# A two-layer hybrid attention step: prompt product tiles in eighths, a third raw weight buffer, and the first item's value rows copied on chip

## What was changed

Prompt-phase product tokens become eighths (three matmuls); FILL counts eighths and gives some to items 2 to 5 that went to items 1, 12 to 14 and 15. The raw weight buffer has three slots. The first item's new value rows are copied by ScalarE from the product tile in PSUM; the other items' are loaded as before. To make room, `co_st` and `pt_new` lie in `osc`, so the copy into `pt_new` waits for the stores of the item before; two constants shrink or go, and the stick-breaking mask of the output becomes two VectorE instructions in place of one.

```diff
+RAW = 3
-MASKS = 3 * P + DEC_SEQ
+MASKS = DEC_SEQ
...
-FILL = {("scores", 0, 0): 1, ("scores", 1, 0): 2, ("slice_t", 1, 0, 0): 1, ("scores", 8, 0): 1,
-        ("prob_t", 9, 1, 0): 1, ("prob_t", 10, 1, 0): 1, ("prob_t", 11, 1, 0): 1, ("prob_t", 12, 1, 0): 2,
-        ("prob_t", 13, 1, 0): 2, ("prob_t", 14, 1, 0): 2, ("prob_t", 15, 0, 0): 1, ("values", 15): 1}
+FILL = {("scores", 0, 0): 2, ("scores", 1, 0): 2, ("scores", 2, 0): 2, ("scores", 3, 0): 2, ("scores", 4, 0): 1,
+        ("scores", 5, 0): 1, ("slice_t", 1, 0, 0): 2, ("scores", 8, 0): 2,
+        ("prob_t", 9, 1, 0): 2, ("prob_t", 10, 1, 0): 2, ("prob_t", 11, 1, 0): 2, ("prob_t", 12, 1, 0): 3,
+        ("prob_t", 13, 1, 0): 3, ("prob_t", 14, 1, 0): 3, ("prob_t", 15, 0, 0): 2, ("values", 15): 1}
...
-        if n + 2 < NBLK * WP:
-            at(pos + 0.02, "load_w", n + 2)
+        if n + RAW < NBLK * WP:
+            at(pos + 0.02, "load_w", n + RAW)
...
-            at(19.35, "load_vn", 0)
...
-    late = [token for pos, _, token in plan if pos >= TILES_ALONE]
+    late = []
+    for pos, _, token in plan:
+        if pos >= TILES_ALONE:
+            late += [(*token, kk) for kk in range(2)] if token[0] == "mm" else [token]
...
-        w_raw = sbuf("A_w_raw", [P, 2, 2 * BLK])
+        w_raw = sbuf("A_w_raw", [P, RAW, 2 * BLK])
-        pt_new = sbuf("A_pt_new", [DEC_SEQ, P])
-        co_st = sbuf("A_co_st", [HD, P])
+        co_st, pt_new = osc[0:HD, :], osc[0:DEC_SEQ, :]
...
                         if n == 0:
-                            load_w(0)
-                            load_w(1)
+                            for r in range(RAW):
+                                load_w(r)
...
                     elif kind == "load_w":
-                        sp.wait_ge(S["w_lo_done"], n - 1)
+                        sp.wait_ge(S["w_lo_done"], n - RAW + 1)
...
-                        if n % DEC_BATCH == 0:
+                        if n in (1, DEC_BATCH):
                             first = ORDER.index("v_" + which) * NT
                             sp.wait_ge(stored[first % 2], 16 * (first // 2 + 1))
-                        if n:
-                            sp.wait_ge(S["pv_done"], (n - 1) * PVR + 1)
+                        sp.wait_ge(S["pv_done"], (n - 1) * PVR + 1)
                         sp.dma_start(v_new, dram["v_" + which][l, rows, :]).then_inc(S["vn_in"], 16)
...
-                        for kk in range(2):
+                        for kk in parts:
...
                         if r == 0:
-                            pe.wait_ge(S["vn_in"], 16 * (n + 1))
+                            if n == 0:
+                                pe.wait_ge(S["v_first"], 1)
+                            else:
+                                pe.wait_ge(S["vn_in"], 16 * n)
...
                             gate, out = blk >= 6, blk not in (6, 7)
+                            if n == ORDER.index("v_da") * NT:
+
+                                nc.scalar.activation(v_new, acc[0:DEC_SEQ, acc_bank(n), :], ACT.Copy).then_inc(S["v_first"], 1)
...
                         if r == 0:
                             if n:
-                                act.wait_ge(S["pv_done"], (n - 1) * PVR + 1)
+                                act.wait_ge(S["co_stored"], 16 * NC * n)
                             nc.scalar.activation(pt_new[:, :], tr[0:DEC_SEQ, 0:P], ACT.Copy).then_inc(S["round_free"], 1)
...
-                            ins = nc.vector.tensor_tensor(osc[:, :], ov[:, 0:P], own[:, :], ALU.mult)
+                            for u in range(2):
+                                cols = slice(u * HD, (u + 1) * HD)
+                                ins = nc.vector.tensor_scalar(osc[:, cols], ov[:, cols], const["map_sel"][:, u:u + 1], None, ALU.mult)
...
                         dve.wait_ge(S["sel_done"], n + 1)
-                        if n:
-                            dve.wait_ge(S["co_stored"], 16 * NC * n)
```

More of the change, by code:

```diff
@@ L222, in mix_plan @@
         for step in steps:
-            quarters = FILL.get(step[:4] if step[0] in ("slice_t", "prob_t") else step, 0)
-            while late and (quarters or late[0][0] != "mm"):
+            eighths = FILL.get(step[:4] if step[0] in ("slice_t", "prob_t") else step, 0)
+            while late and (eighths or late[0][0] != "mm"):
                 token = late.pop(0)
-                quarters -= token[0] == "mm"
+                eighths -= token[0] == "mm"
                 early.append(token)
@@ L250, in phase_mix @@
     with scope:
-        names = ["x_in0", "x_in1", "consts_in", "nw_in", "w_raw0", "w_raw1", "hn_ready", "sq_done", "var_ready",
+        names = ["x_in0", "x_in1", "consts_in", "nw_in", "w_raw0", "w_raw1", "w_raw2", "hn_ready", "sq_done", "var_ready",
                  "sd_ready", "ht_tr", "ht_hi", "ht_lo", "w_hi_done", "w_lo_done", "w_used", "mm_done", "free0", "free1",
@@ L255, in phase_mix @@
                  "turned", "round_free", "probs_ready", "new_masked", "functions_done", "scanned",
-                 "vn_in", "pv_done", "osc_ready", "sel_done", "c_o_ready", "co_stored",
+                 "vn_in", "v_first", "pv_done", "osc_ready", "sel_done", "c_o_ready", "co_stored",
                  "p_surv_set", "p_turned", "p_f_a", "p_f_v", "p_raw_ready", "p_masked", "p_qk_done", "p_max_ready", "p_s_free",
@@ L310, in phase_mix @@
         ov = psum("A_ov", [P, BLK])
-        ident, nlam, lam_c, own, pair_sum, lam_row = (const[k] for k in ("ident", "nlam", "lam_c", "own", "pair_sum", "lam_row"))
-        mask_new = const["masks"][:, 3 * P:MASKS]
-        x_sems, w_sems = [S["x_in0"], S["x_in1"]], [S["w_raw0"], S["w_raw1"]]
+        ident, nlam, lam_c, pair_sum, lam_row = (const[k] for k in ("ident", "nlam", "lam_c", "pair_sum", "lam_row"))
+        mask_new = const["masks"][:, :]
+        x_sems, w_sems = [S["x_in0"], S["x_in1"]], [S[f"w_raw{s}"] for s in range(RAW)]
         k_sems, v_sems = const["cached"][l][0:NPIECE], const["cached"][l][NPIECE:]
@@ L360, in load_w @@
                 def load_w(n):
-                    sp.dma_start(w_raw[:, n % 2, :], dram["w_in"][l, n // WP, n % WP]).then_inc(w_sems[n % 2], 16)
+                    sp.dma_start(w_raw[:, n % RAW, :], dram["w_in"][l, n // WP, n % WP]).then_inc(w_sems[n % RAW], 16)
                 def load_slice(h, dst, src, sem):
@@ L387, in prompt @@
                         if (h, n) == (1, 0):
-                            sp.wait_ge(S["vn_in"], 16 * ITEMS_S)
+                            sp.wait_ge(S["vn_in"], 16 * (ITEMS_S - 1))
                         sp.dma_start(dst[qb * P:(qb + 1) * P, cols], o_st[:, n % 4, :]).then_inc(S[f"p_ost{n % 4}"], 16)
@@ L534, in _ @@
                     elif kind == "mm":
-                        p = token[2]
+                        p, parts = token[2], token[3:] or (0, 1)
                         blk, i = n // NT, n % NT
@@ L541, in _ @@
                             pe.wait_ge(S["w_lo_done"], blk * WP + p + 1)
-                        if p == 0 and n > TILES_ALONE:
+                        if p == 0 and n > TILES_ALONE and 0 in parts:
                             pe.wait_ge(free[(n - 1) % 2], (n - 1) // 2 + 1)
@@ L553, in _ @@
                                                         start=(k == 0 and j == 0), stop=(k == KC - 1 and j == 2))
-                        if i == NT - 1 and p < WP - 1:
+                        if 1 not in parts:
+                            pass
+                        elif i == NT - 1 and p < WP - 1:
                             last.then_inc(S["w_used"], 1)
@@ L689, in _ @@
                     elif kind == "split":
-                        act.wait_ge(w_sems[n % 2], 16 * (n // 2 + 1))
+                        act.wait_ge(w_sems[n % RAW], 16 * (n // RAW + 1))
                         if n >= WSLOTS:
@@ L697, in _ @@
                                 act.wait_ge(S["mm_done"], (blk + 1) * NT)
-                        nc.scalar.activation(w_hi[:, n % WSLOTS, :], w_raw[:, n % 2, :], ACT.Copy).then_inc(S["w_hi_done"], 1)
+                        nc.scalar.activation(w_hi[:, n % WSLOTS, :], w_raw[:, n % RAW, :], ACT.Copy).then_inc(S["w_hi_done"], 1)
                     elif kind == "evac":
@@ L912, in _ @@
                         dve.wait_ge(S["w_hi_done"], n + 1)
-                        nc.vector.tensor_tensor(w_lo[:, n % WSLOTS, :], w_raw[:, n % 2, :], w_hi[:, n % WSLOTS, :].bitcast(F32),
+                        nc.vector.tensor_tensor(w_lo[:, n % WSLOTS, :], w_raw[:, n % RAW, :], w_hi[:, n % WSLOTS, :].bitcast(F32),
                                                 ALU.subtract).then_inc(S["w_lo_done"], 1)
@@ L1356, in build @@
         const = {"ident": sbuf("ident", [P, P]), "masks": sbuf("masks", [P, MASKS]),
-                 "own": sbuf("own", [P, P]), "pair_sum": sbuf("pair_sum", [P, HEAD_DIM]),
+                 "pair_sum": sbuf("pair_sum", [P, HEAD_DIM]),
                  "map_sel": sbuf("map_sel", [P, 2])}
@@ L1394, in shape_constants @@
         "c_ident": f(q == k),
```

(4 more changed lines are left out.)

## What the kernel has to compute

```python
def mixer_layer(x, q_pos, past, norm_w, w_in, lam_qk, subln_w, w_proj_da, w_proj_sb, w_out, lam_init):
    h = rms_norm(x, norm_w)
    u = h @ w_in                       # 1024 x 6144
    qd, kd, vd, gd, qs, ks, vs, gs, ga, gb = jnp.split(u, IN_SPLITS, axis=-1)
    ...                                # rotary on qd, kd; cached rows before kd, vd, ks, vs for the samples
    o_da = diff_attn_block(...)        # 4 heads: softmax(q1 k1) - lam * softmax(q2 k2), times v
    o_sb = sb_attn_block(...)          # 8 heads: stick-breaking weights, times v
    y_da = (rms_norm(o_da, subln_w) * (1.0 - lam_init)).reshape(b, t, DA_WIDTH) * jax.nn.silu(gd)
    y_sb = o_sb.reshape(b, t, SB_WIDTH) * jax.nn.silu(gs)
    merged = jax.nn.sigmoid(ga) * (y_da @ w_proj_da) + jax.nn.sigmoid(gb) * (y_sb @ w_proj_sb)
    return x + merged @ w_out, (kd, vd, ks, vs)
```

## Baseline

| what | value |
|---|---|
| time, median of 3 | 2952.77 us (2947.43 to 2954.59) |
| profiled execution | 2952.31 us, span 2950.5 us |
| TensorE matmul busy | 2682.6 us (91%) |
| VectorE busy | 1593.2 us (54%) |
| ScalarE busy | 898.5 us (30%) |
| mean granted clock | 0.951 |
| products L552, start to start | 0.23 us |
| DMA issue to landing, new value rows | 1.5/1.6/9.3 us (min/median/max) |
| gates stored from A_stage, median | 2.1 us |

### Its profile

The page is one execution under the profiler, slowest core; times in us unless marked ns, Lnnn a source line. Parts: engine busy times, 40 slices in busy tenths (PEclk is TensorE's granted clock), DMA queues, the critical chain, the costliest instruction groups (busy, mean ns, idle before and its releaser), DMA issues. The chain is left out here.

```text
span 2950.5 us, 50496 instructions
## 1 busy us (share of the span) xinstructions
PE 2682.6 (91%) x21040; PEld 2052.4 (70%) x21040; DVE 1593.2 (54%) x2127; ACT 898.5 (30%) x1633; POOL 235.9 (8%) x516
## 2 busy tenths in 40 slices
PE   6989999999999899789969899999999998996998
PEld 5766777767666666568757667777676666765787
DVE  5634445535376676554356344455353766665553
ACT  3122223222354444321031222232223444443211
POOL 0011111001010011000000011110100100110000
PEclk9999999999999899889979999999999999997999
DMA  4377887767412111443243778877674121114442
GB/s 154 140 283 278 306 310 270 276 220 281 159 44 62 48 44 44 147 143 128 93 153 138 285 282 309 299 280 266 221 286 153 43 64 46 46 41 147 153 140 79
DMA packets 214458, 505.85 MB, mean 171 GB/s; under 512 B 39904, under 2 KB 110688, under 8 KB 181472
## 3 DMA queue, kind: packets, MB, share of 16 engines
q1 hardware_dynamic: 177376, 234.28, 23.9%
q0 software_dynamic: 36864, 268.45, 23.9%
HBM read 427.14 MB, written 75.50 MB: 170 GB/s over the span
## 5 line engine op out<-in xcount | busy, mean ns | idle before, releaser
L552 PE MATMUL A_acc<-A_w_hi,A_ht_hi 128*128 128x512 f32 x1728 | 727.7, 421 | 47.9 <-DVE A_w_lo L913 31.3
L552 PE MATMUL A_acc<-A_w_hi,A_ht_lo 128*128 128x512 f32 x1728 | 686.8, 397 | 0.0
L552 PE MATMUL A_acc<-A_w_lo,A_ht_hi 128*128 128x512 f32 x1728 | 686.2, 397 | 0.0
L552 PEld LDWEIGHTS A_acc<-A_w_hi,A_ht_hi 128*128 128x128 f32 x1728 | 332.6, 192 | 138.9 <-DVE A_w_lo L913 35.5
L552 PEld LDWEIGHTS A_acc<-A_w_hi,A_ht_lo 128*128 128x128 f32 x1728 | 330.9, 191 | 74.9
L552 PEld LDWEIGHTS A_acc<-A_w_lo,A_ht_hi 128*128 128x128 f32 x1728 | 332.8, 193 | 56.5
L928 DVE STREAM_TRANSPOSE A_kt<-A_kt 128x2048 f32<-128x2048 f32 x128 | 293.0, 2302 | 84.0 <-DMA A_kt<-in_cache_da_k 70.7
L518 PEld LDWEIGHTS A_ov<-A_kt,A_probs 128*128 128x128 f32 x1728 | 219.5, 204 | 71.2 <-issue 53.2
L518 PE MATMUL A_ov<-A_kt,A_probs 128*128 128x64 f32 (+1 forms) x1728 | 240.0, 294 | 10.1 <-issue 5.5
L497 PE MATMUL A_csc<-A_kt 64*128 64x512 f32 (+3 forms) x768 | 215.4, 558 | 24.1 <-ACT A_v L660 24.1
L913 DVE TENSOR_TENSOR A_w_lo<-A_w_raw,A_w_hi 128x1024 fp32r<-128x1024 f32 x96 | 116.0, 1216 | 175.1 <-ACT A_w_hi L698 174.8
(11 more groups left out here) (138 smaller groups left out, 3398.0 us busy)
## 6 DMA issues: line engine op xcount, KB each, us to landing
A_kt<-in_cache_da_k POOLq DMA_DIRECT2D x64, 1024.0 KB, 11.0
A_v<-in_cache_da_v POOLq DMA_DIRECT2D x64, 1024.0 KB, 5.7
A_kt<-in_cache_sb_k POOLq DMA_DIRECT2D x64, 1024.0 KB, 11.5
A_v<-in_cache_sb_v POOLq DMA_DIRECT2D x64, 1024.0 KB, 5.5
A_w_raw<-in_w_in SPq DMA_DIRECT2D x96, 512.0 KB, 5.2
tmp_gates<-A_stage SPq DMA_DIRECT2D x72, 256.0 KB, 2.1
D_gate<-tmp_gates SPq DMA_DIRECT2D x72, 256.0 KB, 3.5
D_w_raw<-in_w_merge SPq DMA_DIRECT2D x32, 512.0 KB, 5.8
```

The source lines that it names most:

```text
L552: last = nc.tensor.matmul(acc[:, acc_bank(n), :], h[:, k, rows], w[:, slot, cols], start=(k == 0 and j == 0), stop=(k == KC - 1 and j == 2))
```

## A guess before measuring

TensorE, busy for 91% of the span, was taken to bound the kernel. Gains of 20 us (value rows), 10 us (third raw buffer) and 8 us (moved eighths) sum to 38: 2952.8 - 38 = about 2915 us, range 2886 to 2944.

## Timing with the edit

Change in run time: +0.94%.

The changed kernel took 2977.18 us (median of 4 runs, 2974.07 to 2982.91), the kernel before 2951.74 us in the same comparison: ratio 1.0094, 95% interval 1.0082 to 1.0106. It is 25 us slower, where a gain of 38 us had been forecast.

A forecast was written before the change was run, and what follows sets the result against it.

The forecast's parts named there:

- slower 0.07: Whole kernel: the chance given to a slower result was 0.07, against faster 0.82 and within 0.3% 0.11.
- the lead: Boundaries between items: the previous item's four output stores have about one product tile, 5.5 us, to land before the new-weight copy.
- the way to slower: 14 differential-item boundaries: stores landing in 9.3 us would cost nearly 4 us each, 53 us, about 2968 us; slower 0.07.
- the eighths that move between items: Prompt's attention: six eighths per head moved from late to early items fill holes, about 1 us a head net, 8 us.
- The copied value rows: First item's value product, each layer: 7 us less waiting and 3 us for the clock, 20 us in all.
- The third raw buffer: Products waiting 31.3 us for weight remainders, mostly at layers' starts: one more load overlaps, taking a third, 10 us.

## Looking back

### Why the prediction was wrong

The forecast was 2915 us, 38 us of gain; the kernel took 2977.18 us, 25 us more than before. The gains were real, and larger than forecast; two new waits, one of them named and set aside, cost more than all of them.

**The main cause: the copy of the new weights waits for the stores of the item before.** To make room for the third buffer, the output staging and the new weights were laid into one tile. With the staging moved to rows of another tile that the sample items do not use, and the waits that go with it, the kernel took 2926.55 us: the shared tile cost 50.6 us. The prediction named this wait, but put it at nothing in its sum and gave slower 0.07. The step that failed is the lead: it held that the four stores "have about one product tile (5.5 us) to land" before the copy, and that this is enough. Neither half holds. In the kernel before, at the 14 boundaries between differential items, the copy came 2.6 to 5.3 us behind the issue of the first store at twelve, and 0.84 us ahead of it at two. In the changed kernel the copy had to wait until 6.8 to 11.0 us behind that issue, at all 14. At the two worst boundaries a weight load and another store stood ahead of the stores in SyncE's queue, which the prediction left out: in layer 1 5.4 us of the 14.6 us from the output to the copy, with TensorE idle for 7.37 us.

The trace of the kernel before had the answer. Its 32 stores of the differential items in layer 1 took 4.6 us at the least, 5.5 at the median and 11.2 at the most to land, each, and SyncE needs 1.7 us or more to issue four of them. The prediction took the landing of other transfers, the loads of the value rows, in place of this row. (The 1.5 and 1.6 us in the table of the profile before are for all transfers that touch the value tile, most of them stores of the prompt's attention, 1.6 us at the median; the loads alone took 1.7, 3.6 and 9.3 us.)

That its price for the way to slower, 53 us, came near 50.6 is in part luck. It was 14 times nearly 4 us. TensorE waited for the copy 11 times, 37.9 us in all, 34.5 of them at six boundaries. The rest is the clock, which that price did not have: in the profiled executions the same matmuls were busy for 2695.8 us in the changed kernel and for 2678.9 with the staging moved, 16.9 us less, at a mean granted clock of 0.952 and 0.959; 3.2 us went back into waits for cached values.

**The second cause: a product tile that ends inside a step.** The prediction counted the eighths that move between items (six a pass, 8 us of gain over both layers) and not where the tiles end. After item 12 a pass had handed out 23 eighths, a tile ends at 24, and the three at item 13 straddle that end. The next tile shares the accumulator bank and waited for ScalarE's evacuation: 8 waits, 26.2 us. With one eighth moved from item 13 to item 12 the kernel took 2952.16 us, 25.0 us less. The work taken from the late items was not the cause, since that run still has it early. With all eighths at their old places the kernel took 2955.52 us, 3.4 us more, and the intervals of the two overlap: the 8 us are not shown, nor is any gain clear of noise. The prediction also had all six eighths come from late items; two of them come from item 1, itself an early one.

**The copied value rows: right in mechanism, a little small.** Forecast 20 us: 14 of wait and 6 of clock over both layers. With both losses out (the staging moved and the one eighth moved), loading the rows from memory again took 2910.26 us against 2894.53: 15.7 us. In the profiled executions that is 12.1 us of idle time and 3.9 us of matmul time. As foreseen, the cached values then ended the wait, some 5 us a layer later: the waits for them were 16.0 us with the copy and 6.1 us without.

**The third raw buffer: undersized.** Forecast 10 us, as a third of the 31.3 us of waits for weight remainders, thought to lie mostly at the layers' starts. With both losses out, going back to two buffers took 2928.42 us against 2894.53: 33.9 us. The waits fell to 9.5 us, not to two thirds, and in layer 1 of the kernel before 13.5 of the 15.8 us came after the start, between 160 and 791 us, where the caches are loaded and the DMA engines were busy for 73% of the time.

**The sum as measured.** With both losses out the kernel takes 2894.53 us, 57.2 us under the kernel before; the third buffer (33.9) and the copied rows (15.7) are 49.6 of that. Store wait 50.6 and tile end 25.0 make 75.6 us against it, which would leave 18 us of loss; measured are 25. The difference of 7 us is not clear of noise: the ratios with the staging moved have intervals of 6 and 7 us to either side. In the profiled executions it lies in the prompt's attention: 865.8 us with both losses out, 876.2 with only the eighth moved, though both run that stage alike, but for one wait at its start. The matmuls there were busy for 762.1 and 772.3 us, at granted clocks of 0.95 in both layers against 0.93 and 0.94. Why the clock was higher no run shows.

### What to carry to other kernels

When two buffers are laid into one, measure in the trace, at every turn, how long before the new writer the old reader's transfer is issued, and set beside it how long that very transfer takes to land under the same load. Where the first is shorter, the sharing is a wait, and its price is at most what is missing, the delay in the issuing queue included (less what the engine on the path can do meanwhile), and the matmul time that a lower granted clock adds. When fine-grained work is handed out to fill holes, add up the running count and see where each accumulation ends: an end in the middle of a step makes the next one wait for an evacuation in another engine's queue. A small chance for a named rival needs a row that speaks against it.

### What the runs showed of the hardware

The four output stores of an item are small, 16 rows of 128 floats each. In the changed kernel those of layer 1's differential items still took 4.6 us at the least, 5.5 at the median and 9.5 at the most from issue to landing, while the caches were loaded (280 GB/s between 160 and 470 us). Those of the layer's last item, issued from 791.8 us on, took 1.4 us each, when the transfers had fallen to 51 GB/s (788 to 794 us). The Trainium skill, page "DMA: Bandwidth & Descriptors", section "Anatomy of one DMA — SWDGE (gpsimd) path", puts the fixed cost of a transfer at about 2.0 us, which it measured for transfers that GpSimd issues. These stores are issued by SyncE: the 1.4 us lie below that figure, the median of 5.5 us under load far above it.

The new places of the eighths made ScalarE load its function tables 16 times more, since a sigmoid evacuation now falls among the exponentials of the differential items; each load took 1283 ns in the trace and ScalarE's busy time rose from 898.5 to 917.3 us. The Trainium skill, page "ScalarE: Activation LUTs", section "What ACT_TABLE_LOAD costs", gives ~1283 ns for the load; the trace agrees. With all eighths at the old places ScalarE was busy for 898.0 us, and yet the kernel took 2955.52 us; with one eighth moved from item 13 to item 12 it was busy for 917.4 us and the kernel took 2952.16. So the loads cost the kernel nothing that shows.
